# Meta states, first scores and first chunk keys placed between the output gate's five projections, with four weight splits after them

## The chip, the cores and the metric

One core of a Trainium2 chip runs the whole program. Its engines are TensorE (PE in the rows; its weight loads are PEld), VectorE (DVE), ScalarE (ACT), GpSimd (POOL) and SyncE (SP), each with its own in-order instruction stream; they meet at semaphores. The metric is the device time of one execution in microseconds (us), lower is better.

## The reference

Two layers of a streaming encoder over 512 tokens and 16 learned meta tokens, width 1024. Layer 0 mixes tokens by windowed attention, layer 1 by gated linear attention (GLA); each mixer is followed by a mixture of experts (MoE). Everything of this case lies in the GLA mixer of layer 1:

```python
def gla_mixer(h, w_in, w_gate_up, b_gate, norm_g, w_out):
    proj = h @ w_in                       # q, k (512 wide), v, r (1024 wide), g_low (16)
    log_a = log_sigmoid(g_low @ w_gate_up + b_gate) / GLA_TAU
    b_cum = cumsum(log_a, within chunks of 64)
    q_dec, k_inv = q * DK**-0.5 * exp(b_cum), k * exp(-b_cum)
    k_end = k * exp(b_last - b_cum)
    a = where(causal, q_dec @ k_inv.T, 0)          # in each chunk and head
    # over the chunks: o_n = q_dec @ state + a @ v;  state = dec * state + k_end.T @ v
    o = o * rsqrt(mean(o * o) + RMS_EPS)
    return (o * norm_g * silu(r)) @ w_out
```

There are 4 heads with keys of 128 and values of 256. The 16 meta tokens come first, so they make the state with which the first chunk of real tokens starts.

## The kernel before, in words

All streams are written out by hand; nothing is scheduled by a tool. A place in the program is thus a place in the code of one engine, and the order between engines is set by semaphores.

**Weights.** A weight unit is 128x1024 float32 (512 KB). SyncE loads units into a ring of 8 raw buffers, ScalarE copies each to a rounded high part (`split_hi`), VectorE subtracts to a low part (`split_lo`), and TensorE multiplies with three matmuls for each product (`three`, lines 2015 to 2017). A raw buffer is free for the next load once its `split_lo` is done (`lo_done`). Units `U_GR` (8 of them) are the weights of the output gate r, `U_GO` (8) those of the output projection, `U_MOE1` those of the following MoE.

**The output gate.** r is made in eight pieces of 128 tokens by 512 columns. `g_project(m + 11, ...)` on TensorE makes a piece in PSUM bank 6 or 7 with 24 matmuls; `r_gate(m)` on ScalarE applies Silu into `zrow`, `r_norm(m)` on VectorE multiplies by the norm's gain, and `store_r(m)`, issued by ScalarE, writes the piece to the DRAM scratch `r_d`. Pieces 0 to 4 are made in a row, pieces 5 to 7 inside the first three steps of the recurrence.

**What the recurrence needs first.** TensorE transposes the meta keys of the four heads (line 2387, bank 0), ScalarE copies them to SBUF (line 1242, `rbuf`), and TensorE makes the meta state of each head from them (line 2393, banks 1 and 5 in turn); VectorE scales each into `state` (line 1903). VectorE's `keys_to_end(n)` makes the keys decayed to the chunk's end (lines 1874 to 1879). `g_scores(n)` on TensorE makes scores and turned keys of step n (lines 2404 to 2412); `causal_scores(n)` on VectorE masks them into `at_sb` (lines 1890 to 1895) and `k_tokens(n)` on ScalarE copies the turned keys (line 1247).

**The recurrence.** Eight steps, step n being tile n // 2 and one pair of heads. `g_step(n)` on TensorE makes the outputs (lines 2426 and 2427) and the state's update (line 2435), then calls `g_scores(n + 1)`; steps 0 to 2 are followed by a projection of the gate. It begins with a wait for `causal_scores(n)` (`at_done`) and, from step 1, for ScalarE's copy of the outputs of the step before (`o_copied`). On VectorE a step is: the state's update (line 1957), `causal_scores(n + 1)`, `keys_to_end(n + 2)`, and in steps 2, 4 and 6 the gating of a finished tile (`g_gate`, line 1918), which waits for the tile's r to be read back from `r_d` into `rbuf` by GpSimd's queue (lines 778, 799). GpSimd's load for tile 0 waits for `sb_done` (all four states) and for pieces 0 and 4 in `r_d`.

**The order around the change.** Before, TensorE makes the five pieces 0 to 4, then the meta keys, then the four meta states, then `g_scores(0)`, then the steps. ScalarE gates five pieces, then splits `U_GO` 0 to 3, and only then copies the meta keys. VectorE treats five pieces, then splits the same four units, and only then makes the first keys, the states and the first masked scores.

Of the kernel before, what the change touches and what calls it, by code (L numbers as in the profile page):

```python
# [18 lines left out]
ACT = mybir.ActivationFunctionType  # L19
X = mybir.AxisListType.X  # L20

P = 128
D = 1024
KD = D // P
SEQ = 512
META = 16
L = SEQ + META
TILES = SEQ // P
# [17 lines left out]
GH = 4  # L46
# [20 lines left out]
U_GR = U_GL + 10  # L67
U_GO = U_GR + 8
# [4 lines left out]
def build_trunk(nc, x, meta_tokens, attn_w_in, attn_sinks, attn_w_out, gla_w_in, gla_w_gate_up, gla_b_gate,  # L73
# [3 lines left out]
    with ctx:  # L77
# [25 lines left out]
        ident = sb("ident", [P, P], F32)  # L103
# [80 lines left out]
        rbuf = halves[:, 2, 1, :]  # L184
# [9 lines left out]
        kinv = take(GH * L).rearrange("p (h n) -> p h n", h=GH)  # L194
# [7 lines left out]
        bank = ctx.enter_context(nc.psum_tensor("bank", [P, 8, 512], F32))  # L202
# [195 lines left out]
        dec_done = sem("dec_done")  # L398
# [6 lines left out]
        kt_full = sem("kt_full")  # L405
# [521 lines left out]
        def _(act):  # L927
# [16 lines left out]
            def split_hi(u):  # L944
                s = u % RING
                act.wait_ge(raw_landed[s], 16 * (u // RING + 1))
                if u >= RING:

                    unit_used(act, (u | 1 if gate_up_unit(u) else u) - RING)
                nc.scalar.activation(split_unit(w_hi, u), raw_unit(u), ACT.Copy).then_inc(hi_done, 1)  # L950
# [10 lines left out]
            u = 0  # L961
# [235 lines left out]
            def store_r(m):  # L1197
                act.wait_ge(r_ready, m + 1)
                act.dma_start(r_d[cols(m % 4), 512 * (m // 4):512 * (m // 4) + 512], r_piece(m)
                              ).then_inc(r_stored[m % 4], 16)  # L1200
# [27 lines left out]
            def r_gate(m):  # L1228
                act.wait_ge(gv_full, m + 11)
                if m >= 4:  # L1230
                    act.wait_ge(r_stored[m % 4], 16)
                nc.scalar.activation(r_piece(m), bank[:, 6 + (m + 1) % 2, :], ACT.Silu).then_inc(gv_out, 1)

            for m in range(TILES + 1):
                r_gate(m)
                if m:
                    store_r(m - 1)
            for u in range(U_GO, U_GO + 4):
                split_hi(u)

            act.wait_ge(kt_full, 1)
            nc.scalar.activation(rbuf[0:META, 0:GH * P], bank[0:META, 0, :], ACT.Copy).then_inc(ktok_done, 1)

            def k_tokens(n):

                act.wait_ge(kt_full, n + 2)
                nc.scalar.activation(ktok, bank[:, 5, 0:2 * P].rearrange("p (b n) -> p b n", b=2),
                                     ACT.Copy).then_inc(ktok_done, 1)

            def g_copy(what, t):  # L1250
                m = gtp_at[(what, t)]
# [9 lines left out]
                act.wait_ge(h3_ready, t + 1)  # L1261
                act.dma_start(h3_d[cols(t), :], zrow[:, t % 2, :]).then_inc(h_stored[t % 2], 16)

            k_tokens(0)
            for n in range(GM):
                t, heads = pair(n)
                act.wait_ge(go_full, n + 1)
# [54 lines left out]
        def _(dve):  # L1322
# [10 lines left out]
            def split_lo(u):  # L1333
                dve.wait_ge(hi_done, u + 1)
                nc.vector.tensor_tensor(split_unit(w_lo, u), raw_unit(u), split_unit(w_hi, u).bitcast(F32),  # L1335
                                        ALU.subtract).then_inc(lo_done, 1)
# [10 lines left out]
            u = 0  # L1347
# [509 lines left out]
            def r_norm(m):  # L1857
                dve.wait_ge(gv_out, 11 + m)
                nc.vector.tensor_tensor(r_piece(m), r_piece(m), gb[:, 0, 512 * (m // 4):512 * (m // 4) + 512],
                                        ALU.mult).then_inc(r_ready, 1)  # L1860

            for m in range(TILES + 1):
                r_norm(m)
            for u in range(U_GO, U_GO + 4):
                split_lo(u)

            def keys_to_end(n):

                t, heads = pair(n)
                hs = slice(heads[0], heads[1] + 1)  # L1870
                if n:

                    dve.wait_ge(kt_full, n + 1)
                mark(nc.vector.tensor_tensor(kend[:, :, 0:3:2, :],
                                             kinv[:, hs, cols(t)].rearrange("p h (c n) -> p h c n", c=2),
                                             dec[:, hs, 2 * t:2 * t + 2].unsqueeze(3).to_broadcast([P, 2, 2, CHUNK]),
                                             ALU.mult))
                settle()
                nc.vector.tensor_tensor(kend[:, :, 1, :], kend[:, :, 0, :],
                                        dec[:, hs, 2 * t + 1:2 * t + 2].to_broadcast([P, 2, CHUNK]),  # L1880
                                        ALU.mult).then_inc(kend_done, 1)

            def causal_scores(n):
                t, heads = pair(n)
                hs = slice(heads[0], heads[1] + 1)
                dve.wait_ge(kt_full, n + 2)
                for c in range(2):
                    r = slice(c * CHUNK, (c + 1) * CHUNK)
                    mask = causal[r, r].bitcast(mybir.dt.uint16).unsqueeze(1).to_broadcast([CHUNK, 2, CHUNK])
                    nc.vector.copy_predicated(at_sb[r, :, r], mask,  # L1890
                                              bank[r, 0, 0:2 * P].rearrange("p (b n) -> p b n", b=2)[:, :, r])
                nc.vector.tensor_copy(at_sb[0:CHUNK, :, CHUNK:P],
                                      bank[0:CHUNK, 0, 2 * P:3 * P].rearrange("p (b n) -> p b n", b=2))
                late = qdec[:, hs, t * P + CHUNK:t * P + P]
                nc.vector.tensor_tensor(late, late, dec[:, hs, 2 * t:2 * t + 1].to_broadcast([P, 2, CHUNK]),
                                        ALU.mult).then_inc(at_done, 1)

            dve.wait_ge(dec_done, GH)
            keys_to_end(0)
            for h in range(GH):  # L1900

                dve.wait_ge(um_full, h + 1)
                nc.vector.tensor_scalar(state[:, h, :], bank[:, (1, 5)[h % 2], 0:DV], dec[:, h, GCH:], None,
                                        ALU.mult).then_inc(sb_done, 1)
            causal_scores(0)
            keys_to_end(1)

            def g_var():
                nc.vector.tensor_scalar(ssq[:, 1, :], ssq[:, 0, :], 1.0 / DV, RMS_EPS, ALU.mult,
# [82 lines left out]
        def _(pe):  # L1992
# [386 lines left out]
                                         xT_hi[:, k, n], xT_lo[:, k, n], k == 0, k == KD - 1)  # L2379
                    last.then_inc(qk_full, 1)  # L2380

            for m in range(TILES + 1):
                g_project(m + 11, m % 4, U_GR + 4 * (m // 4))

            pe.wait_ge(dec_done, GH)
            for h in range(GH):
                last = nc.tensor.transpose(bank[0:META, 0, h * P:(h + 1) * P], kinv[:, h, SEQ:L], ident[:])
            last.then_inc(kt_full, 1)
            pe.wait_ge(ktok_done, 1)
            for h in range(GH):  # L2390
                if h >= 2:
                    pe.wait_ge(sb_done, h - 1)
                nc.tensor.matmul(bank[:, (1, 5)[h % 2], 0:DV], rbuf[0:META, h * P:(h + 1) * P],
                                 vm[:, h * DV:(h + 1) * DV], start=True, stop=True).then_inc(um_full, 1)
# [91 lines left out]
                                            start=(k == 0), stop=(k == KD - 1))  # L2486
                last.then_inc(lg_full, 1)

            g_scores(0)
            pe.wait_ge(prm[3], 16 * 7)  # L2490
            for n in range(GM):
                g_step(n)
# [49 lines left out]
```

## Time and profile before

| | us |
|---|---|
| median of 3 runs | 985.2 |
| lowest and highest of them | 984.38, 988.4 |
| the profiled execution's own time | 987.19 |
| its span, first to last instruction | 985.4 |
| TensorE busy in the span | 820.4 (83%) |
| VectorE busy | 659.8 (67%) |
| ScalarE busy | 509.1 (52%) |
| GpSimd busy | 153.9 (16%) |

The times in the rows are microseconds from the start of the span; the profiled execution took 1.8 us more than its span, at its two ends. "PEclk" is the granted TensorE clock, where 1.00 is 2.4 GHz and 0.50 is 1.2 GHz. The span has six parts in time: attention, the first MoE, the GLA projections, the recurrence with the output projection, routing, and the second MoE. The change lies between 589 us, where the first gate piece begins, and 642 us, where step 1 of the recurrence begins.

### The profile page before, as it was taken

The numbers are of one execution on the slowest core, as the hardware profiler recorded it, in microseconds if no ns is written. First come the engines' busy times: TensorE is split into PE (matmuls) and PEld (weight loads), VectorE is DVE, ScalarE is ACT, GpSimd is POOL, SyncE is SP. The second block draws the span as 40 slices with busy tenths as digits, with TensorE's granted clock in tenths as the row PEclk, the third lists the DMA queues.
The fourth block names the chain that finished last, engine by engine and source line by source line (L and its number), as shares of the span: only waits on it lengthen the run. The fifth ranks groups of instructions, "written<-read, shape, count | busy, mean of one in ns | idle before, by whom it ended". The sixth has DMA issues, their size and how long they took to land.

```text
span 985.4 us, 13562 instructions
## 1 busy us (share of the span) xinstructions
PE 820.4 (83%) x4700; PEld 689.4 (70%) x4700; DVE 659.8 (67%) x1186; ACT 509.1 (52%) x786; POOL 153.9 (16%) x158
## 2 busy tenths in 40 slices
PE   5999798989459999984999999698984699999930
PEld 4999677767348777772888998587873587777710
DVE  5415776674839889897774541446758398888768
ACT  5223555554248788883125651244332488888610
POOL 1400001212212222310000000001332122232100
PEclk7999799989669999996999999799996699999955
DMA  9932100101829999998306222216228299999451
GB/s 282 243 102 70 44 1 26 44 1 60 284 88 319 372 363 371 366 367 278 117 31 205 77 83 75 96 54 225 65 76 293 87 333 364 369 365 361 179 198 64
DMA packets 75519, 182.15 MB, mean 185 GB/s; under 512 B 11584, under 2 KB 31248, under 8 KB 75456
## 3 DMA queue, kind: packets, MB, share of 16 engines
q1 hardware_dynamic: 57440, 136.40, 40.0%
q0 software_dynamic: 13824, 32.04, 9.3%
q10 hardware_dynamic: 4192, 12.91, 3.4%
q8 instruction: 35, 0.57, 0.2%
q14 instruction: 28, 0.23, 0.1%
HBM read 170.42 MB, written 27.39 MB: 201 GB/s over the span
## 4 chain that ended last, share of the span: by engine, by line
PE 50%; DMA 21%; DVE 19%; issue 5%; ACT 4%; SPq 0%; ACTq 0%; DVEq 0%; POOL 0%; POOLq 0%
DMA w_raw<-in_moe_w_gate_dram 15%; PE bank L2015 13%; PE bank L2017 12%; PE bank L2016 12%; DVE w_lo L1566 3%; PE bank L2102 2%; DVE w_lo L1335 1%; ACT xT_hi L1066 1%; DMA arena<-y_d 1%; ACT w_hi L1053 1%; DMA arena<-r_d 1%; DMA y_d<-arena,idx 1%; DVE zrow L1491 1%; PE bank L2205 1%; PE bank L2139 1%
## 5 line engine op out<-in xcount | busy, mean ns | idle before, releaser
L2015 PE MATMUL bank<-w_hi,xT_hi 128*128 128x512 f32 (+1 forms) x712 | 289.5, 407 | 9.4 <-DVE xT_lo L1686 4.7
L2017 PE MATMUL bank<-w_lo,xT_hi 128*128 128x512 f32 (+1 forms) x712 | 278.7, 391 | 0.0
L2016 PE MATMUL bank<-w_hi,xT_lo 128*128 128x512 f32 (+1 forms) x712 | 278.3, 391 | 0.0
L1566 DVE TENSOR_TENSOR w_lo<-w_raw,w_hi 128x1024 fp32r<-128x1024 f32 x182 | 216.8, 1220 | 8.2 <-ACT w_hi L1053 7.7
L1053 ACT ACTIVATE w_hi<-w_raw 128x1024 fp32r<-128x1024 f32 x182 | 189.8, 1059 | 32.5 <-DMA w_raw<-in_moe_w_gate_dram 17.8
L2015 PEld LDWEIGHTS bank<-w_hi,xT_hi 128*128 128x128 f32 x712 | 138.1, 194 | 38.2 <-DVE xT_lo L1686 5.5
L2017 PEld LDWEIGHTS bank<-w_lo,xT_hi 128*128 128x128 f32 x712 | 136.9, 192 | 29.1
L2016 PEld LDWEIGHTS bank<-w_hi,xT_lo 128*128 128x128 f32 x712 | 137.6, 193 | 24.5
L1335 DVE TENSOR_TENSOR w_lo<-w_raw,w_hi 128x1024 fp32r<-128x1024 f32 x64 | 81.4, 1316 | 57.8 <-ACT w_hi L950 57.8
L2015 PE MATMUL bank<-xT_hi,w_hi 128*128 128x264 f32 x304 | 87.9, 289 | 3.2 <-DVE xT_lo L1341 2.5
L2017 PE MATMUL bank<-xT_lo,w_hi 128*128 128x264 f32 x304 | 87.5, 288 | 0.0
L2016 PE MATMUL bank<-xT_hi,w_lo 128*128 128x264 f32 x304 | 86.9, 286 | 0.0
L1686 DVE TENSOR_TENSOR xT_lo<-bank,xT_hi 128x1024 fp32r<-128x1024 f32 x32 | 39.2, 1225 | 54.4 <-ACT xT_hi L1066 54.4
L725 POOL DMA_INDIRECT y_d<-arena,idx x30 | 39.6, 1321 | 223.1 <-ACT arena L1072 214.5
L950 ACT ACTIVATE w_hi<-w_raw 128x1024 fp32r<-128x1024 f32 x64 | 64.2, 1048 | 19.6 <-PE bank L2017 17.2
L2015 PEld LDWEIGHTS bank<-xT_hi,w_hi 128*128 128x128 f32 x304 | 58.2, 192 | 5.4 <-DVE xT_lo L1341 2.9
L2016 PEld LDWEIGHTS bank<-xT_hi,w_lo 128*128 128x128 f32 x304 | 58.5, 193 | 0.0
L2017 PEld LDWEIGHTS bank<-xT_lo,w_hi 128*128 128x128 f32 x304 | 58.2, 191 | 0.0
L2205 PE MATMUL bank<-ident,arena 128*128 128x128 f32 x256 | 36.1, 287 | 13.4 <-DMA arena<-h_d,idx 12.4
L2205 PEld LDWEIGHTS bank<-ident,arena 128*128 128x128 f32 x256 | 34.7, 195 | 17.1 <-DMA arena<-h_d,idx 12.9
L701 POOL DMA_INDIRECT arena<-h_d,idx x32 | 37.4, 1170 | 51.6 <-PE bank L2205 24.4
L1066 ACT ACTIVATE xT_hi<-bank 128x1024 fp32r<-128x1024 f32 x32 | 32.4, 1012 | 23.6 <-PE bank L2205 23.6
(271 smaller groups left out, 1056.2 us busy)
## 6 DMA issues: line engine op xcount, KB each, us to landing
w_raw<-in_moe_w_gate_dram SPq DMA_DIRECT2D x64, 512.0 KB, 10.0
w_raw<-in_moe_w_up_dram SPq DMA_DIRECT2D x64, 512.0 KB, 10.2
w_raw<-in_moe_w_down_dram SPq DMA_DIRECT2D x64, 512.0 KB, 9.1
w_raw<-in_gla_w_in_dram SPq DMA_DIRECT2D x24, 512.0 KB, 7.3
arena<-y_d SPq DMA_DIRECT2D x16, 512.0 KB, 7.5
w_raw<-in_attn_w_in_dram SPq DMA_DIRECT2D x12, 512.0 KB, 7.4
h_d<-zrow ACTq DMA_DIRECT2D x10, 512.0 KB, 2.8
w_raw<-in_attn_w_out_dram SPq DMA_DIRECT2D x8, 512.0 KB, 9.4
```

What stands on the lines that cost most here:

```text
L701: pool.indirect_dma_start(xg[:, b % 2, :], None, src, bass.IndirectOffsetOnAxis(ap=idx[:, 0, b:b + 1].bitcast(U32), axis=0), bounds_check= ...
L725: pool.indirect_dma_start(y_d[l], bass.IndirectOffsetOnAxis(ap=idx[:, 1, b:b + 1].bitcast(U32), axis=0), ysb[:, b % 2, :], None, bounds_ch ...
L950: nc.scalar.activation(split_unit(w_hi, u), raw_unit(u), ACT.Copy).then_inc(hi_done, 1)
L1053: nc.scalar.activation(split_unit(w_hi, u0 + r), raw_unit(u0 + r), ACT.Copy).then_inc(hi_done, 1)
L1066: nc.scalar.activation(xT_hi[:, :, c], ps_t[:, :, :], ACT.Copy).then_inc(x_hi_done, 1)
L1335: nc.vector.tensor_tensor(split_unit(w_lo, u), raw_unit(u), split_unit(w_hi, u).bitcast(F32), ALU.subtract).then_inc(lo_done, 1)
L1566: nc.vector.tensor_tensor(split_unit(w_lo, u), raw_unit(u), split_unit(w_hi, u).bitcast(F32), ALU.subtract).then_inc(lo_done, 1)
L1686: nc.vector.tensor_tensor(xT_lo[:, :, c], ps_t[:, :, :], xT_hi[:, :, c].bitcast(F32), ALU.subtract).then_inc(x_lo_done, 1)
L2015: nc.tensor.matmul(acc, a_hi, b_hi, start=first, stop=False)
L2016: nc.tensor.matmul(acc, a_lo, b_hi, start=False, stop=False)
L2017: return nc.tensor.matmul(acc, a_hi, b_lo, start=False, stop=last)
L2205: last = nc.tensor.transpose(ps_t[:, k, :], xg[:, b % 2, k:D:KD], ident[:])
```

## The change

Five orders of work are new; no instruction's shape, no buffer and no transfer is another.

- TensorE: the transposes of the meta keys stand behind gate piece 0, the meta states of heads 0 and 1 behind piece 1, of heads 2 and 3 behind piece 2, and `g_scores(0)` behind piece 3. Piece 4 is followed by step 0 at once.
- ScalarE: the copy of the meta keys follows `r_gate(0)`, and `k_tokens(0)` follows `store_r(2)`. `r_gate(4)` and the four splits of `U_GO` come after that.
- VectorE: `keys_to_end(0)` comes first; then `r_norm(0)`, `r_norm(1)`, states 0 and 1, `r_norm(2)`, states 2 and 3, `r_norm(3)`, `causal_scores(0)`, `keys_to_end(1)`, `r_norm(4)`, and the four `split_lo` last.
- The wait for `dec_done` on TensorE and the one for `ktok_done` move with their work, the latter ahead of each head.
- SyncE's and GpSimd's streams are the same.

```diff
@@ ScalarE @@
-            for m in range(TILES + 1):
-                r_gate(m)
-                if m:
-                    store_r(m - 1)
-            for u in range(U_GO, U_GO + 4):
-                split_hi(u)
-
-            act.wait_ge(kt_full, 1)
-            nc.scalar.activation(rbuf[0:META, 0:GH * P], bank[0:META, 0, :], ACT.Copy).then_inc(ktok_done, 1)
...
+            for m in range(TILES + 1):
+                r_gate(m)
+                if m == 0:
+                    act.wait_ge(kt_full, 1)
+                    nc.scalar.activation(rbuf[0:META, 0:GH * P], bank[0:META, 0, :], ACT.Copy).then_inc(ktok_done, 1)
+                else:
+                    store_r(m - 1)
+                if m == TILES - 1:
+                    k_tokens(0)
+            for u in range(U_GO, U_GO + 4):
+                split_hi(u)
...
-            k_tokens(0)
@@ VectorE @@
-            for m in range(TILES + 1):
-                r_norm(m)
-            for u in range(U_GO, U_GO + 4):
-                split_lo(u)
-
...
-            dve.wait_ge(dec_done, GH)
-            keys_to_end(0)
-            for h in range(GH):
+            def first_state(h):
 
                 dve.wait_ge(um_full, h + 1)
                 nc.vector.tensor_scalar(state[:, h, :], bank[:, (1, 5)[h % 2], 0:DV], dec[:, h, GCH:], None,
                                         ALU.mult).then_inc(sb_done, 1)
+
+            keys_to_end(0)
+            r_norm(0)
+            for m in range(1, 3):
+                r_norm(m)
+                first_state(2 * m - 2)
+                first_state(2 * m - 1)
+            r_norm(3)
             causal_scores(0)
             keys_to_end(1)
+            r_norm(4)
+            for u in range(U_GO, U_GO + 4):
+                split_lo(u)
@@ TensorE @@
-            for m in range(TILES + 1):
-                g_project(m + 11, m % 4, U_GR + 4 * (m // 4))
-
-            pe.wait_ge(dec_done, GH)
-            for h in range(GH):
-                last = nc.tensor.transpose(bank[0:META, 0, h * P:(h + 1) * P], kinv[:, h, SEQ:L], ident[:])
-            last.then_inc(kt_full, 1)
-            pe.wait_ge(ktok_done, 1)
-            for h in range(GH):
+            def meta_keys():
+
+                pe.wait_ge(dec_done, GH)
+                for h in range(GH):
+                    last = nc.tensor.transpose(bank[0:META, 0, h * P:(h + 1) * P], kinv[:, h, SEQ:L], ident[:])
+                last.then_inc(kt_full, 1)
+
+            def meta_state(h):
+
+                pe.wait_ge(ktok_done, 1)
                 if h >= 2:
                     pe.wait_ge(sb_done, h - 1)
...
-            g_scores(0)
+            for m in range(TILES + 1):
+                g_project(m + 11, m % 4, U_GR + 4 * (m // 4))
+                if m == 0:
+                    meta_keys()
+                elif m < 3:
+                    meta_state(2 * m - 2)
+                    meta_state(2 * m - 1)
+                elif m == 3:
+                    g_scores(0)
             pe.wait_ge(prm[3], 16 * 7)
```

On TensorE, before, from the last three matmuls of piece 4 (lines 2015 to 2017) to the end of step 0's outputs: meta keys (2387), meta states (2393), scores of step 0 (2404 to 2412), step 0 (2426 on).

```order
L2015 MATMUL bank<-w_hi,xT_hi 128x512
L2016 MATMUL bank<-w_hi,xT_lo 128x512
L2017 MATMUL bank<-w_lo,xT_hi 128x512
L2387 MATMUL bank<-ident,arena 16x128 x4
L2393 MATMUL bank<-arena 128x256 x4
L2404 MATMUL bank<-arena 128x128 x2
L2408 MATMUL bank<-arena 128x64 x2
L2412 MATMUL bank<-ident,arena 128x128 x2
L2426 MATMUL bank<-arena 128x256
L2427 MATMUL bank<-arena 128x256
```

On TensorE in the changed program, the same end of piece 4 (its lines are now 2020 to 2022) and what follows it: step 0 (2432, 2433, 2441) and the scores of step 1 (2410 to 2418).

```order
L2020 MATMUL bank<-w_hi,xT_hi 128x512
L2021 MATMUL bank<-w_hi,xT_lo 128x512
L2022 MATMUL bank<-w_lo,xT_hi 128x512
L2432 MATMUL bank<-arena 128x256
L2433 MATMUL bank<-arena 128x256
L2432 MATMUL bank<-arena 128x256
L2433 MATMUL bank<-arena 128x256
L2441 MATMUL bank<-arena 128x256 x2
L2410 MATMUL bank<-arena 128x128 x2
L2414 MATMUL bank<-arena 128x64 x2
L2418 MATMUL bank<-ident,arena 128x128 x2
```

The 14 matmuls of meta keys, meta states and first scores that stood between piece 4 and step 0 have gone to the four seams ahead of it.

On VectorE, before, from the five gate pieces (1859) over the four splits (1335), first keys (1874, 1879), four states (1903), first masked scores (1890 to 1895) and second keys to the state's update of step 0 (1957).

```order
L1859 TENSOR_TENSOR zrow<-zrow,gb 128x512 x5
L1335 TENSOR_TENSOR w_lo<-w_raw,w_hi 128x1024 x4
L1874 TENSOR_TENSOR arena<-arena 128x2x2x64
L1879 TENSOR_TENSOR arena<-arena 128x2x64
L1903 TENSOR_SCALAR arena<-bank,arena 128x256 x4
L1890 COPY_PREDICATED arena<-causal,bank 64x2x64 x2
L1892 COPY arena<-bank 64x2x64
L1895 TENSOR_TENSOR arena<-arena 128x2x64
L1874 TENSOR_TENSOR arena<-arena 128x2x2x64
L1879 TENSOR_TENSOR arena<-arena 128x2x64
L1957 SCALAR_TENSOR_TENSOR arena<-arena,bank 128x256 x2
```

On VectorE in the changed program, from gate piece 2 (now line 1860) on: states (1897), masked scores (1886 to 1891), keys (1870, 1875), splits (1336), the state's update of step 0 (1962).

```order
L1860 TENSOR_TENSOR zrow<-zrow,gb 128x512
L1897 TENSOR_SCALAR arena<-bank,arena 128x256 x2
L1860 TENSOR_TENSOR zrow<-zrow,gb 128x512
L1886 COPY_PREDICATED arena<-causal,bank 64x2x64 x2
L1888 COPY arena<-bank 64x2x64
L1891 TENSOR_TENSOR arena<-arena 128x2x64
L1870 TENSOR_TENSOR arena<-arena 128x2x2x64
L1875 TENSOR_TENSOR arena<-arena 128x2x64
L1860 TENSOR_TENSOR zrow<-zrow,gb 128x512
L1336 TENSOR_TENSOR w_lo<-w_raw,w_hi 128x1024 x4
L1962 SCALAR_TENSOR_TENSOR arena<-arena,bank 128x256 x2
```

The four splits stood ahead of the states and the masked scores; they now stand behind both, and directly ahead of step 0's update.

## Rows read from the trace of the kernel before

**Rows 1.** The page's busy times by engine, and the granted clock in 40 slices.

```profile
PE 820.4 (83%) x4700; PEld 689.4 (70%) x4700; DVE 659.8 (67%) x1186; ACT 509.1 (52%) x786; POOL 153.9 (16%) x158
...
PEclk7999799989669999996999999799996699999955
```

**Rows 2.** Stretches: us, busy of PE, PEld, DVE, ACT, POOL (x instructions), PEclk, DMA share, GB/s.

```profile
614.00:616.40 2.40, 2.40 (x13) 1.89 (x12) 0.00 (x0) 0.00 (x0) 0.00 (x0) 1.00 0.00 0
...
618.00:620.00 2.00, 0.00 (x0) 0.00 (x0) 1.96 (x2) 2.00 (x4) 0.00 (x0) 1.00 0.01 2
...
624.00:626.00 2.00, 1.85 (x4) 0.94 (x4) 0.71 (x3) 0.00 (x0) 0.00 (x0) 0.50 0.85 283
...
632.00:634.00 2.00, 2.00 (x6) 1.55 (x6) 0.00 (x0) 0.00 (x0) 0.00 (x0) 0.50 0.00 0
...
636.00:638.00 2.00, 2.00 (x14) 1.78 (x13) 1.77 (x7) 1.12 (x5) 0.00 (x0) 1.00 0.00 0
```

**Rows 3.** PE in order of time: start, us, line, shapes, records, [idle before, releaser].

```profile
616.26 0.60 PE L2387 MATMUL bank<-ident,arena 128*16 128x128 f32 x4
621.37 1.52 PE L2393 MATMUL bank<-arena 16*128 16x256 f32 x4 [4.50 <-ACT arena L1242]
623.78 2.07 PE L2393 MATMUL bank<-arena 16*128 16x256 f32 x4 [0.90 <-DVE arena L1903]
626.52 1.20 PE L2404 MATMUL bank<-arena 128*128 128x128 f32 x4 [0.67 <-DVE arena L1903]
...
630.28 1.19 PE L2426 MATMUL bank<-arena 128*128 128x256 f32 x2 [1.39 <-DVE arena L1895]
```

**Rows 4.** The chain that ended last, in order of time: start, us, what.

```profile
616.20 0.24 PE bank L2017
616.46 0.33 ACT zrow L1232
...
636.81 0.23 PE bank L2015
...
642.30 0.43 PE bank L2426 x2
...
644.89 0.44 PE bank L2404 x4
...
645.96 0.23 PE bank L2015
...
651.44 0.43 PE bank L2426 x2
...
660.58 0.87 PE bank L2452 x8
```

**Rows 5.** ACT in order of time, behind gate piece 4.

```profile
616.96 3.88 ACT L950 ACTIVATE w_hi<-w_raw 128x1024 fp32r<-128x1024 f32 x4
620.74 0.57 ACT L1242 ACTIVATE arena<-bank 16x512 f32<-16x512 f32 x1
```

**Rows 6.** DVE in order of time: behind piece 4, then one step's update and masked scores.

```profile
618.04 4.63 DVE L1335 TENSOR_TENSOR w_lo<-w_raw,w_hi 128x1024 fp32r<-128x1024 f32 x4 [0.25 <-ACT w_hi L950]
622.59 0.42 DVE L1874 TENSOR_TENSOR arena<-arena 128x256 f32<-128x256 f32 x1
...
658.08 1.67 DVE L1918 SCALAR_TENSOR_TENSOR arena<-arena 128x256 f32<-128x256 f32 x4
...
665.06 0.87 DVE L1957 SCALAR_TENSOR_TENSOR arena<-arena,bank 128x256 f32<-128x256 f32 x2
...
666.97 0.42 DVE L1874 TENSOR_TENSOR arena<-arena 128x256 f32<-128x256 f32 x1
```

**Rows 7.** The later pause, from the chain: r of tile 1 read back, then its gating.

```profile
671.56 10.40 DMA arena<-r_d
682.05 1.68 DVE arena L1918 x4
```

**Rows 8.** The queues of POOL and SP: r of tile 0, and the first MoE load.

```profile
644.92 0.54 POOL L778 DMA_DIRECT2D arena<-r_d  x1 [127.21 <-DMA r_d<-zrow]
...
619.29 0.33 SPq L556 DMA_DIRECT2D w_raw<-in_moe_w_gate_dram  x1
```

## The prediction

> **What bounds the kernel now.** I read the page first: TensorE is busy 83% of the span, and no other engine over 67% [rows 1], so the question for an edit of order is where TensorE stands still, and what ends that. The stretches around the place of the change come next: TensorE is full until 616.4, has nothing in 618 to 620, and then works at a granted clock of 0.50, that is 1.2 GHz, which is back at 1.00 only in the stretch from 636 [rows 2]. The clock fell after the engine had stood still, not while it was working.
>
> TensorE in order of time names what it waited for: 4.50 us for ScalarE's copy of the meta keys (L1242), then 0.90, 0.67 and 1.39 us for VectorE, 7.46 us in all [rows 3]. ScalarE was late with that copy because four weight splits stood ahead of it, 616.96 to 620.74, and VectorE began its first keys only at 622.59, behind its own four splits [rows 5, 6]. Both engines had the time before: in 614 to 616.4 neither did anything [rows 2]. The chain of waits runs through just this place, from the end of gate piece 4 over ScalarE and VectorE back to TensorE [rows 4]. So the time is on the path, and it can be had by order alone.
>
> **The sum.** I take two fixed points on TensorE. Piece 4 ends at 616.20 + 0.24 = 616.44. The gate piece behind step 0 begins at 636.81 [rows 4]. Between them lie 20.37 us, in which TensorE does five things: meta keys, meta states, scores of step 0, step 0, scores of step 1. The change leaves the five things and takes away the waits; three of the five then lie ahead of the end of piece 4, which is later by what they take.
>
> What they take at full clock:
> - Step 0: like step 1, from 642.30 to 644.89, 2.59 us [rows 4].
> - Scores, twice: like those of step 2, from 644.89 to the next piece at 645.96, 1.07 us each with the seam to the projection, 2.14 together [rows 4].
> - Meta keys: four transposes. Eight transposes take 0.87 in the chain [rows 4], so 0.44. (The row itself has 0.60 with the last one's end [rows 3].)
> - Meta states: four matmuls of 256 columns with 16 rows of weights. The trace has them only after the pause: four records, two heads, in 2.07 us at half clock [rows 3, 2]. One float32 matmul of 256 columns is two records and 0.43 us at full clock [rows 4]; the 16 rows do not change the columns that are streamed, so I take 0.43 each, 1.72. The upper bound is the half-clock row, 4 x 1.04 = 4.1.
>
> Together 2.59 + 2.14 + 0.44 + 1.72 = 6.89 us in place of 20.37: **13.5 us off**, step 1 at 628.8 in place of 642.30. Of this 7.5 us are the waits and 6.0 what the low clock and its seams cost. Bounds of the term: with the upper price of the meta states 2.4 less, and up to 1 more for four new seams to a projection at 0.23 us, the distance from the end of the last scores (636.19 + 0.39, in the chain) to the projection that the 1.07 already holds once; so 10.1 at worst. There is nothing on the other side but fractions.
>
> **What the moved work must now hide behind.** Each item stands ahead of its use by a projection of 5.5 us (645.96 to 651.44 [rows 4]).
> - The meta keys' copy on ScalarE, 0.57 us, is due one whole piece later. The states (0.48 us each on VectorE) have a piece each, `k_tokens(0)` and the first masked scores have piece 4. TensorE's new waits for `ktok_done` and `sb_done` should all be met on arrival, and nothing is queued behind them that was not there before. The gate pieces have two banks and do not run short: a projection needs the bank of two pieces before.
> - The splits, 4 on each engine, are no longer ahead of the first step but beside it. This is the one tight place. With piece 4 ending at 619.67 (616.44 + 0.44 + 1.72 + 1.07), ScalarE gates it and ends its splits 4.3 us later, at 624.0, as before (616.44 to 620.74 [rows 5]), and the copy of step 0's outputs is there by 624.6. VectorE ends its splits 6.15 us after the piece, as before (616.44 to 622.59 [rows 6]), at 625.8; then it has the state's update of step 0 and the masked scores of step 1, 1.9 us (665.06 to 666.97 [rows 6]), which ends at 627.7. Step 1 wants them at 628.8 (619.67 + 9.14, the distance of steps 1 and 2, 642.30 to 651.44 [rows 4]). So the cover is 1.1 us. If it is gone, each us too many is a us of the gain.
> - Weight loads. The splits free raw buffers, on which SyncE's loads for the next MoE wait; the first was issued at 619.29 [rows 8], now some 3.2 us later. These units are split only after the recurrence, so this costs nothing by itself. They now come nearer to the store of piece 4 and GpSimd's read of tile 0's r, issued at 644.92 and used at 658.08 [rows 8, 6]. Even at the 10.4 us that a crowded read takes [rows 7] it lands 2.8 us ahead of use.
>
> **Does the gain last to the end?** From step 1 on every stream has the order of before. The later pause, where the read of tile 1's r takes 10.40 us among weight loads and ends the wait of VectorE's gating at 682.05 [rows 7], depends on pieces 3 and 7 being stored and on tile 0 being gated, all behind step 1; its rivals for the queue are freed by splits in step 3. All of it moves together. I find no event behind 642 that waits for something that does not move. So I let the whole 13.5 us arrive at the end: the profiled execution goes from 987.19 to 973.7. That execution was 2.0 us above the median of the three runs, so on the median it is 985.2 - 13.5 = **971.7 us**. About 0.5%, 4.9 us, is what a measurement of this kernel can tell from no change.
>
> **The rivals.**
> *The cover is too short.* Step 1 waits for the masked scores behind VectorE's splits. For: 1.1 us of cover rests on rows from another place. Against: nothing new runs beside VectorE there. Price: 1 to 3 us of waiting, and should the clock fall again as after the 4.50 us wait, about 3 more. Gain 8 to 12, likeliest 11, giving 974.2. Chance 14%.
> *The later pause takes the gain.* The read of tile 1's r would end where it did, by transfers that do not move. It would leave at most nothing of the gain, 985.2, within 0.5% of before. Against it stands that each transfer in it is released by moved work. That the changed order does not come about (a wait at a seam that gives back the idle time) ends at the same figure. Chance 5%.
> *The low clock comes back at the seams: slower.* The short float32 matmuls between the pieces would make the granted clock fall in the middle of the projections, where before only a stand-still did. Four projections of 5.48 us and 6.9 us of short work at half clock cost 28.8 us more, less the 13.5: 1000.5. It decides from 13.5 us of full-clock work done at 0.50. Against: steps 1 to 3 have the same mixture of projections and short matmuls, and the chain shows the same period twice, 9.14 us from 642.30 to 651.44 and again to 660.58, where the next short work starts [rows 4]; that is the full-clock price. Chance 4%.
> In the Trainium skill, "TensorE: Matmul & The Clock Gate", section "A second HAM failure mode: psum-queue depth-cycling", a kernel that went from PSUM bank to bank between groups of matmuls is told to have idled briefly at each and to have lost and regained its clock again and again. This change adds four such places, so by that page the 1000.5 would be the figure to expect, and by the rows of steps 1 and 2 the 971.7. The trace does not agree with that rule here: steps 1 and 2 go over five banks in the same manner, at the full-clock period.
> *More than the sum.* The 10.40 us read of tile 1's r is a matter of which packets it meets [rows 7]; if it meets fewer after the move, up to 5 us more go, to 966.7 at best. Chance 7%.
>
> **The numbers.** The forecast 971.7 has 70%, with a range of its own from 970 to 974 (sum 13.5, less 2 for price and seams, and the runs' own scatter). The short cover takes 14%, more than the sum 7%, the absorbed gain 5%, the low clock 4%. From 968.5 to 977.0 the range holds the forecast, nearly all of the short cover and half of the greater gain, some 8 in 10 and a little over; the absorbed gain and the low clock are left out. Faster by over 0.5%: 0.91. Within 0.5%: 0.05. Slower by over 0.5%: 0.04.
>
> **What would show it.** In the profile after, TensorE has no wait of over 1 us between the first gate piece and step 3, and a clock of 1.00 over that whole stretch; meta states stand at 0.43 us a head; step 1 starts near 628.8; the four splits on VectorE run beside step 0 and are followed at once by the update; the pause before the gating of tile 1 is still there, some 13.5 us earlier. The prediction is wrong if TensorE waits ahead of step 1 for VectorE, if the clock shows 0.50 between two pieces, or if the start of the second MoE has moved by less than step 1 has.

## The result, and the profile after

| | median us | lowest, highest | ratio to the kernel before, 95% interval |
|---|---|---|---|
| before, 4 runs | 984.79 | 984.03, 988.4 | |
| changed, 4 runs | 975.26 | 973.25, 977.12 | 0.9896 [0.9873, 0.9919] |
| changed, again, 5 runs | 972.78 | 971.95, 974.87 | 0.987 [0.9846, 0.9895] |
| changed, a third time, 6 runs | 973.03 | 969.88, 976.09 | 0.988 [0.9851, 0.9909] |

The changed kernel is faster by 1.0 to 1.3%, some 10 to 13 us. The first set gives 975.26, 3.6 us above the forecast of 971.7. That is inside the stated range, 968.5 to 977.0, but above the 970 to 974 that the forecast claimed for itself; the two later sets lie 1.1 and 1.3 us above it, inside both. The profiled execution took 975.71 us, with a span of 974.0.

First the stretches of the changed kernel that answer to [rows 2], with the same columns.

```profile
614.00:616.40 2.40, 2.40 (x17) 2.18 (x16) 1.11 (x3) 0.98 (x2) 0.00 (x0) 1.00 0.29 109
618.00:620.00 2.00, 2.00 (x10) 1.65 (x10) 0.00 (x0) 0.00 (x0) 0.00 (x0) 1.00 0.04 8
624.00:626.00 2.00, 2.00 (x14) 1.77 (x13) 2.00 (x2) 2.00 (x4) 0.00 (x0) 1.00 0.44 145
632.00:634.00 2.00, 2.00 (x16) 1.86 (x15) 0.90 (x3) 0.63 (x2) 0.00 (x0) 1.00 0.43 167
```

TensorE is busy throughout, and the granted clock is 1.00 where it stood at 0.50. In time order its short work has no wait left, against 7.46 us in [rows 3]:

```profile
595.08 0.60 PE L2391 MATMUL bank<-ident,arena 128*16 128x128 f32 x4
601.08 1.13 PE L2399 MATMUL bank<-arena 16*128 16x256 f32 x4
607.81 1.13 PE L2399 MATMUL bank<-arena 16*128 16x256 f32 x4
614.45 0.60 PE L2410 MATMUL bank<-arena 128*128 128x128 f32 x4
...
620.99 0.59 PE L2432 MATMUL bank<-arena 128*128 128x256 f32 x2
...
630.12 0.59 PE L2432 MATMUL bank<-arena 128*128 128x256 f32 x2
```

These are the meta keys, two states and two states, the first scores, step 0 and step 1, with a gate piece of 5.48 us between each and the next. The same view puts step 1 of the kernel before at 642.14 and the start of its first gate piece at 589.04; here that piece starts at 589.62. So from the first piece to step 1 it was 53.10 us and is 40.50: **12.6 us less**, where the sum said 13.5. (The chain below gives the same instructions starts some 0.16 us later than this view.) The chain, which [rows 4] showed to run over ScalarE and VectorE here, stays on TensorE and shows what the two pairs of states cost:

```profile
595.25 0.44 PE bank L2391 x4
...
601.15 1.06 PE bank L2399 x4
...
607.88 1.06 PE bank L2399 x4
...
621.15 0.43 PE bank L2432 x2
...
630.28 0.43 PE bank L2432 x2
```

VectorE, against [rows 6]: gate piece 4 (L1860), the four splits (L1336), the update of step 0 (L1962), and the masked scores of step 1 (L1886 to L1891).

```profile
621.82 0.69 DVE L1860 TENSOR_TENSOR zrow<-zrow,gb 128x512 f32<-128x512 f32 x1 [4.05 <-ACT zrow L1232]
622.76 4.64 DVE L1336 TENSOR_TENSOR w_lo<-w_raw,w_hi 128x1024 fp32r<-128x1024 f32 x4 [0.25 <-ACT w_hi L950]
627.31 0.87 DVE L1962 SCALAR_TENSOR_TENSOR arena<-arena,bank 128x256 f32<-128x256 f32 x2
...
629.01 0.29 DVE L1891 TENSOR_TENSOR arena<-arena 128x128 f32<-128x128 f32 x1
629.22 0.42 DVE L1870 TENSOR_TENSOR arena<-arena 128x256 f32<-128x256 f32 x1
```

The scores are ready at about 629.2, when the next instruction starts, and step 1 begins on the chain at 630.28: a cover of 1.1 us, as worked out ahead, or 0.9 by the start in time order, 630.12.

Then the later pause. GpSimd's queue, beside [rows 8] and [rows 7]: the first load behind the recurrence's piece 7, the read of tile 1's r, and two marks further on.

```profile
653.42 0.53 POOL L782 DMA_DIRECT2D gb<-in_ln_g_dram  x1 [17.95 <-DVE zrow L1860]
...
659.76 0.53 POOL L799 DMA_DIRECT2D arena<-r_d  x1
...
691.81 0.57 POOL L793 DMA_DIRECT2D arena<-r_d  x1 [3.16 <-DVE arena L1923]
...
701.83 2.67 POOL L665 TENSOR_TENSOR zrow<-zrow,gb 128x1024 f32<-128x1024 f32 x1 [3.22 <-ACT zrow L942]
```

and the same marks of the kernel before:

```profile
665.44 0.53 POOL L782 DMA_DIRECT2D gb<-in_ln_g_dram  x1 [19.99 <-DVE zrow L1859]
...
703.67 0.57 POOL L793 DMA_DIRECT2D arena<-r_d  x1 [3.04 <-DVE arena L1918]
...
712.44 2.67 POOL L665 TENSOR_TENSOR zrow<-zrow,gb 128x1024 f32<-128x1024 f32 x1 [1.97 <-ACT zrow L942]
```

The differences are 12.0 (12.6, less the 0.6 by which the profiled execution was late at its first gate piece), 11.9, and then only 10.6. Between the last two marks 1.25 us are lost. They were lost on TensorE, further ahead: there its clock differs. In the kernel before, the pause ended like this (columns as in [rows 2]):

```profile
682.00:684.00 2.00, 0.22 (x1) 0.22 (x2) 1.67 (x4) 0.00 (x0) 0.00 (x0) 0.85 0.00 0
684.00:686.00 2.00, 2.00 (x10) 1.91 (x10) 0.00 (x0) 0.21 (x1) 0.53 (x1) 0.50 0.27 51
686.00:688.00 2.00, 2.00 (x9) 1.69 (x8) 1.15 (x2) 0.81 (x1) 0.00 (x0) 0.80 0.56 217
```

and in the changed one like this:

```profile
670.00:672.00 2.00, 0.20 (x1) 0.20 (x2) 1.67 (x4) 0.00 (x0) 0.00 (x0) 0.70 0.00 0
672.00:674.00 2.00, 2.00 (x10) 1.91 (x10) 0.00 (x0) 0.19 (x1) 0.53 (x1) 0.50 0.30 63
674.00:676.00 2.00, 2.00 (x6) 1.64 (x5) 1.14 (x1) 0.83 (x1) 0.00 (x0) 0.50 0.53 205
676.00:678.00 2.00, 2.00 (x7) 1.59 (x7) 1.97 (x4) 0.60 (x1) 0.00 (x0) 0.59 0.01 2
```

The pause is the same, the low clock behind it longer by about 3 us. On the chain, TensorE's work from the end of the pause to the next projection takes 7.60 us (671.80 to 679.40) where it took 6.22 (683.78 to 690.00), 1.4 us more. The start of the second MoE, by GpSimd's first indexed read of `h_d` for it (the first gather), shows the loss too, before and after:

```profile
764.57 1.06 POOL L701 DMA_INDIRECT arena<-h_d,idx  x1 [8.98 <-DVE idx L1656]
```

```profile
754.15 1.06 POOL L701 DMA_INDIRECT arena<-h_d,idx  x1 [8.99 <-DVE idx L1657]
```

It moved by 10.42 us, and step 1 by 12.02 (642.14 to 630.12). Whether the changed order makes that low clock longer is one question for the runs below.

### The profile page after: what moved, and what is told of

It is laid out like the page before. It is cut to its first block, busy times and chain, and to the rows that moved or that the text cites. A ratio compares the mean times of both kernels' runs of the same rounds, so it can differ in the third digit from the quotient of the medians.

```text
span 974.0 us, 13564 instructions
## 1 busy us (share of the span) xinstructions
PE 815.0 (84%) x4700; PEld 685.2 (70%) x4700; DVE 658.3 (68%) x1186; ACT 509.3 (52%) x786; POOL 154.2 (16%) x158
## 4 chain that ended last, share of the span: by engine, by line
PE 51%; DMA 20%; DVE 19%; issue 5%; ACT 4%; SPq 0%; ACTq 0%; DVEq 0%; POOL 0%; POOLq 0%
DMA w_raw<-in_moe_w_gate_dram 15%; PE bank L2020 13%; PE bank L2022 13%; PE bank L2021 13%; DVE w_lo L1567 3%; PE bank L2107 2%; ACT xT_hi L1066 1%; DMA arena<-y_d 1%; PE bank L2210 1%; DMA arena<-r_d 1%; DVE arena L1417 1%; DVE zrow L1492 1%; PE bank L2144 1%; DMA y_d<-arena,idx 1%; DVE ln_st L1483 1%
## 5 line engine op out<-in xcount | busy, mean ns | idle before, releaser
L1336 DVE TENSOR_TENSOR w_lo<-w_raw,w_hi 128x1024 fp32r<-128x1024 f32 x64 | 81.5, 1317 | 56.9 <-ACT w_hi L950 56.8
L2210 PE MATMUL bank<-ident,arena 128*128 128x128 f32 x256 | 35.7, 285 | 12.6 <-DMA arena<-h_d,idx 12.2
L665 POOL TENSOR_TENSOR zrow<-zrow,gb 128x1024 f32<-128x1024 f32 (+1 forms) x7 | 17.0, 2426 | 172.2 <-ACT zrow L942 172.2
## 6 DMA issues: line engine op xcount, KB each, us to landing
w_raw<-in_moe_w_up_dram SPq DMA_DIRECT2D x64, 512.0 KB, 10.2
```

Source lines behind the costliest of these rows:

```text
L2210: last = nc.tensor.transpose(ps_t[:, k, :], xg[:, b % 2, k:D:KD], ident[:])
```

## The experiments

Each kernel was timed beside the kernel before on the same chip. "Local" is the time on TensorE from the start of the meta keys to the start of step 1 in the profiled execution, where the order of before is kept; it is 642.14 - 616.26 = 25.88 us in the kernel before.

**The changed kernel again.**

> The changed kernel again, with more rounds. Theory (waits of 7.5 us and low-clock work gone, all of it arriving at the end but for the length of the later low-clock stretch): 10 to 13 us under the kernel before, a low clock of 2 to 7 us behind the later pause, different in length from execution to execution. Rival (the changed order itself costs time later): the same loss behind step 4 in every execution, gain below 9.

Measured 972.78 us, ratio 0.987 [0.9846, 0.9895], 12.8 us less. From the meta keys at 594.00 to step 1 at 629.04 it took 35.04 us, to the hundredth what the first execution took (595.08 to 630.12). The low clock behind the pause was long again, and the last two marks lay 9.90 us apart (690.87 and 700.77), against 8.77 in the kernel before. The second MoE's first gather moved by 11.49 us, step 1 by 13.10.

**And a third time.**

> The changed kernel once more, beside the next one. Theory: 10 to 13 us under the kernel before, its start of the first meta keys anywhere in 594 to 596 and its low clock behind the later pause 3 to 6 us long.

Measured 973.03 us, ratio 0.988 [0.9851, 0.9909]. This time the marks lie 8.68 us apart (691.56 and 700.24), and the clock behind the pause is back earlier, as in the kernel before:

```profile
672.00:674.00 2.00, 2.00 (x10) 1.91 (x9) 0.00 (x0) 0.33 (x1) 0.44 (x1) 0.50 0.38 98
674.00:676.00 2.00, 2.00 (x10) 1.73 (x9) 1.27 (x2) 0.78 (x2) 0.00 (x0) 0.86 0.45 172
```

The second MoE's first gather moved by 12.23 us, step 1 by 11.89. So the rival of the same loss behind step 4 in every execution falls. The length of that low clock differs between executions of one and the same kernel, and is worth 1.2 us. Of the kernel before there is one profile, so whether the long one is rarer there is not known. The first meta keys, ahead of which nothing differs, started at 595.08, 594.00 and 595.21 in the three: another us of scatter that comes from earlier stages.

**Only the splits moved.**

```diff
 (ScalarE; VectorE's four split_lo move likewise, behind keys_to_end(1))
-            for u in range(U_GO, U_GO + 4):
-                split_hi(u)
             act.wait_ge(kt_full, 1)
...
             k_tokens(0)
+            for u in range(U_GO, U_GO + 4):
+                split_hi(u)
```

> The kernel before with one part of the change: ScalarE and VectorE put the four splits behind the first keys, states and masked scores; TensorE keeps all of that behind gate piece 4. Theory: the 4.50 us wait shrinks to about 0.7 and the masked scores leave 1.3, four short waits of 3 to 3.5 us in all, the clock stays at 1.00, the gate piece behind step 0 begins 10 to 11 us earlier, and the gain is about 9. Rival (only the work between the projections helps): gain under 4.

Measured 980.04 us, ratio 0.994 [0.9922, 0.9959]: 5.9 us less, where 9 was expected. Local: 615.51 to 635.72, 20.21 us, 5.7 less. The waits shrank as expected, but the clock did not hold. TensorE in order of time, with its waits in brackets:

```profile
615.51 0.60 PE L2386 MATMUL bank<-ident,arena 128*16 128x128 f32 x4
616.83 1.13 PE L2392 MATMUL bank<-arena 16*128 16x256 f32 x4 [0.72 <-ACT arena L1239]
618.15 1.84 PE L2392 MATMUL bank<-arena 16*128 16x256 f32 x4 [0.19 <-DVE arena L1900]
620.66 1.19 PE L2403 MATMUL bank<-arena 128*128 128x128 f32 x4 [0.67 <-DVE arena L1900]
...
624.42 1.19 PE L2425 MATMUL bank<-arena 128*128 128x256 f32 x2 [1.40 <-DVE arena L1892]
```

and its granted clock in three stretches of it:

```profile
618.00:620.00 2.00, 1.84 (x4) 0.93 (x4) 0.97 (x3) 0.00 (x0) 0.00 (x0) 0.60 0.00 0
...
624.00:626.00 2.00, 1.58 (x4) 1.34 (x5) 1.97 (x5) 2.00 (x3) 0.00 (x0) 0.50 0.04 8
628.00:630.00 2.00, 2.00 (x13) 1.83 (x12) 2.00 (x4) 0.60 (x1) 0.00 (x0) 0.84 0.94 221
```

No wait is over 1.4 us, yet the clock is at 0.50 for some 10 us: the 0.60 of the first stretch puts the fall at about 618.4, the 0.84 of the last the return at about 628.6. When it fell, only the waits of 0.72 and 0.19 us lay behind it. Moving the splits is worth a little under half of the gain; in these runs the rest came only with the short work between projections.

**The changed order, splits ahead of the first masked scores.**

```diff
             r_norm(3)
+            r_norm(4)
+            for u in range(U_GO, U_GO + 4):
+                split_lo(u)
             causal_scores(0)
             keys_to_end(1)
-            r_norm(4)
-            for u in range(U_GO, U_GO + 4):
-                split_lo(u)
```

> The changed kernel with one part undone on VectorE: the four splits stand ahead of the first masked scores again, TensorE's order is the new one. Theory: step 0 waits for the masked scores some 7 us behind gate piece 4, the clock falls to 0.50 in it, and 9 to 11 of the 12.6 us are lost: 1 to 4 us under the kernel before. Rival (the place on TensorE is what counts): within 3 us of the changed kernel.

Measured 982.79 us, ratio 0.9976 [0.996, 0.9993], 2.4 us under the kernel before (by the ratio) and 10.0 over the changed one of the same set. One line says it: step 0 waits where the changed kernel has none.

```profile
628.06 1.19 PE L2432 MATMUL bank<-arena 128*128 128x256 f32 x2 [7.51 <-DVE arena L1891]
```

From the meta keys at 594.50 to step 1 at 639.53 it is 45.03 us, 9.99 more than the 35.04: the local loss and the measured one agree. The new order on TensorE and ScalarE, and of the first keys and states on VectorE, keeps a fifth of the gain (2.6 of 12.6 us) while VectorE's splits stand in the way.

**The kernel before, TensorE busy in the long wait.**

```diff
             last.then_inc(kt_full, 1)
+            pe.wait_ge(gv_out, 14)
+            for k in range(20):
+                nc.tensor.matmul(bank[:, 6, :], xT_hi[:, k % KD, 0:P], w_hi[:, (U_GR + 4) % RING, 0:512], start=True,
+                                 stop=True)
             pe.wait_ge(ktok_done, 1)
```

> The kernel before with 20 more matmuls of 512 columns, whose result nobody uses, in TensorE's wait for the meta keys' copy (4.5 us of work in a wait of 4.50 us). All waits stay. Theory: the clock stays at 1.00 through the place, the moved work takes 6.9 us and not 12.9, and the kernel is 4 to 6 us faster than before. Rival (the low clock there costs nothing, since the work hides behind VectorE): no difference.

Measured 984.14 us, ratio 0.9977 [0.996, 0.9994], 2.3 us less (by the ratio) where 4 to 6 was expected; local 618.34 to 643.28, 24.94 us, 0.9 less. The 20 matmuls filled the wait, and the clock fell all the same:

```profile
624.00:626.00 2.00, 0.71 (x4) 0.31 (x2) 1.97 (x5) 0.00 (x0) 0.00 (x0) 0.90 0.71 180
```

The 0.90 puts the fall at about 625.6, in the first of the waits left, of 1.28 us; 0.67 and 1.39 us followed. From the meta keys to step 0 it is 14.02 us (618.34 to 632.36), as in the kernel before (616.26 to 630.28): the states were faster, and VectorE, behind its splits, gave nothing of it on. So the rival is right for that part.

**The kernel before, TensorE busy in all waits there.** The same matmuls as `fill(n)`, 21 ahead of the first state, 6 and 2 ahead of the third and fourth, 3 ahead of the first scores, 6 ahead of step 0.

```diff
+            pe.wait_ge(gv_out, 14)
...
+            fill(21)
             pe.wait_ge(ktok_done, 1)
             for h in range(GH):
                 if h >= 2:
+                    fill((6, 2)[h - 2])
                     pe.wait_ge(sb_done, h - 1)
...
```

> The kernel before with 38 matmuls of 512 columns, whose result nobody uses, in all of TensorE's waits at the place: 21 ahead of the first meta state, 6 and 2 ahead of the third and fourth, 3 ahead of the first scores, 6 ahead of step 0. All orders and waits of before stay. With 20 in the first wait alone the clock fell some 7 us later all the same. Theory (the clock falls where short work and waits follow one another, and what it costs is the work at half speed on the way to the masked scores): the clock stays at 1.00, the gate piece behind step 0 begins 5 to 6 us earlier than in the kernel before, and the time is 5 to 6 us less. Rival (the low clock is a matter of the 16-row matmuls themselves): the clock falls again, gain under 3.

Measured 982.0 us, ratio 0.9973 [0.9954, 0.9991], 2.7 us less (by the ratio). The clock was 1.00 in every stretch of the place, as in this one:

```profile
624.00:626.00 2.00, 2.00 (x7) 0.88 (x6) 0.51 (x2) 0.00 (x0) 0.00 (x0) 1.00 0.97 375
```

So the 16-row matmuls do not bring it down by themselves, and the rival is out in that form. Whether the clock falls sooner beside them than it would beside full ones, as it did behind two short waits in the run with only the splits moved, no run shows. Yet local is 616.17 to 638.59, 22.42 us, only 3.5 less, not 5 to 6. VectorE shows what took the place of the low clock: it still begins the keys at 622.50, behind its splits, and the masked scores at 628.11, where the kernel before had them at 622.59 and 628.93.

```profile
622.50 0.42 DVE L1874 TENSOR_TENSOR arena<-arena 128x256 f32<-128x256 f32 x1
...
628.11 0.61 DVE L1890 COPY_PREDICATED arena<-causal,bank 64x128 f32<-64x128 uint16 x2 [1.47 <-PE bank L2422]
```

While the order of before stands, full clock saves 3.5 us: 0.8 up to step 0 (616.17 to 629.38, 13.21 in place of 14.02) and 2.7 from there to step 1. Most of what it saves ahead of step 0 is waited for again (the filling overshoots the waits by some tenths, too).

**The cover of step 1.** Copies of one subtraction of 128x1024 behind VectorE's splits in the changed kernel, one and three.

```diff
             for u in range(U_GO, U_GO + 4):
                 split_lo(u)
+            for _ in range(3):
+                mark(nc.vector.tensor_tensor(gb[:, 1, :], gb[:, 0, :], gb[:, 0, :], ALU.subtract))
+                settle()
```

> The changed kernel with one more subtraction of 128x1024 on VectorE behind the four splits (about 1.25 us, its result goes to a part of the gain buffer that nobody reads before it is loaded again). Theory (cover of about 1.1 us for the masked scores of step 1): the scores come 0.1 to 0.2 us too late, no difference in time, within 1 us of the changed kernel. Rival (no cover is left): 1.2 us and the clock's fall with it, 3 us slower.

> The changed kernel with three such subtractions, about 3.8 us. Theory: step 1 waits 2.6 to 2.8 us for the masked scores; 2.7 us slower if the clock holds as in the full-clock stretch around it, up to 4 if it falls. Rival (VectorE's work there is hidden anyway, cover over 3.8 us): no difference from the changed kernel.

With one, 972.15 us, ratio 0.986 [0.984, 0.988]: no difference from the changed kernel, whose ratios were 0.987 to 0.990 in other sets, and step 1 waits 0.34 us. With three, 977.61, ratio 0.992 [0.9899, 0.9941], 5.5 over the kernel with one in the same set, where at most 4 was expected. Step 1 of the two, in this order:

```profile
630.69 0.70 PE L2435 MATMUL bank<-arena 128*128 128x256 f32 x2 [0.34 <-DVE arena L1891]
```

```profile
633.41 1.22 PE L2435 MATMUL bank<-arena 128*128 128x256 f32 x2 [2.85 <-DVE arena L1891]
```

The three subtractions took 3.73 us, the wait is 2.85, and the clock fell behind it (0.50 in 634 to 636), which made the work of step 1, from its start to the next scores, 4.34 us (633.41 to 637.75) in place of 2.59 (630.12 to 632.71): a wait of 2.85 us cost about 4.6. Between the two kernels the time from the first scores to step 2 differs by 4.15 us (29.54 and 25.39); the other 1.3 of the 5.5 were not traced.

**The later pause.** GpSimd reads tile 1's r as soon as it may, no longer behind loads that wait for piece 7; on the changed kernel and on the one before.

```diff
             pool.dma_start(rbuf, r_d[0:P, :]).then_inc(r_landed, 16)
+            pool.wait_ge(gated, 1)
+            pool.wait_ge(r_stored[1], 32)
+            pool.dma_start(rbuf, r_d[cols(1), :]).then_inc(r_landed, 16)
             pool.wait_ge(r_ready, 8)
...
-                if t < 2:
+                if t == 1:
                     pool.wait_ge(gated, t + 1)
                     pool.dma_start(rbuf, r_d[cols(t + 1), :]).then_inc(r_landed, 16)
```

> The changed kernel with one wait at the later pause taken away: GpSimd issues the read of tile 1's r as soon as tile 0 is gated and pieces 1 and 5 are stored, ahead of the loads of the next gains and residual rows, which wait for piece 7. Theory (the later pause of TensorE, 4.1 us, and 5 to 6 us of low clock behind it are a matter of this read): pause and low clock go, 6 to 7 us under the changed kernel, about 966. Rival (something else is late there too, the weight splits or the gains): under 2 us.

> The kernel before with the same early read. Theory (the two places are independent, and all of the gain at the first one moves the second): 5 to 7 us under the kernel before, the same as on the changed kernel. Rival (the change's gain is partly a matter of the later pause): a difference of over 3 us between the two.

> The changed kernel with the early read of tile 1's r once more, beside the changed kernel. Theory: 4 to 7 us under the changed kernel, 15 to 19 under the kernel before. Rival (the difference seen before was scatter): under 2 us.

On the changed kernel: 967.61 us, ratio 0.9808 [0.9785, 0.983], and again, beside the changed kernel's 973.03, 965.24, ratio 0.9814 [0.9778, 0.9849]. On the kernel before: 980.52, ratio 0.9954 [0.9937, 0.9971], 4.5 us less, a little under the 5 to 7 expected. In the changed kernel the read is issued at 647.42 instead of 659.76, and TensorE's turn of tile 1 no longer waits:

```profile
647.42 0.53 POOL L781 DMA_DIRECT2D arena<-r_d  x1 [12.89 <-DVE arena L1926]
```

```profile
666.92 1.03 PE L2461 MATMUL bank<-ident,arena 128*128 128x128 f32 x8
```

The granted clock is 1.00 in every microsecond from 652 to 692, so the pause and the low clock behind it are both a matter of this read. The early read is worth 5 to 8 us on the changed kernel (967.61 against the 972.15 of the kernel with one subtraction more, in the same set; 965.24 against 973.03) and 4.5 on the kernel before. The intervals are too wide to say that these differ. The two places add up: 0.986 times 0.9954 is 0.9815, and 0.9808 and 0.9814 were measured. This version is some 18 us under the kernel before.

## Why the prediction was right, and where it was off

- **What bounds the place.** Right. The four splits on each engine ahead of the meta keys' copy and of the first keys held TensorE; with them behind, no wait is left between the first gate piece and step 1.
- **The sum.** Off by 0.9 us of 13.5, in the term that had no row at full clock. The meta states were put at 0.43 us a head, as for any 256 columns; the chain has 1.06 for two heads, and another 0.1 to 0.2 go at the change to the projection. The short works begin 6.00, 6.73, 6.64 and 6.54 us apart (595.08, 601.08, 607.81, 614.45, 620.99), and 5.48 of each is the projection: 0.52 + 1.25 + 1.16 + 1.06 = 3.99 us of short work where 3.23 was counted. That is 0.8 of the 0.9. The step that was off is the scaling: 256 columns with 16 rows were given the time of 256 columns with 128. The row that the prediction took as its upper bound had the right figure in it: 2.07 us for two heads at half clock [rows 3], halved, is 1.04, and the chain has 1.06. The bound, 2.4 and 1 less, held it with room.
- **The clock.** The forecast of 1.00 through the whole place was right. But the sentence that the clock "fell after the engine had stood still, not while it was working" holds in its first half only, even in the kernel before. These are two of its stretches that [rows 2] leaves out:

```profile
620.00:622.00 2.00, 0.64 (x3) 0.57 (x4) 2.00 (x3) 1.31 (x2) 0.00 (x0) 0.99 0.76 229
622.00:624.00 2.00, 1.10 (x4) 0.39 (x3) 1.97 (x5) 0.00 (x0) 0.00 (x0) 0.50 0.85 248
```

The clock was 1.00 through the 4.50 us wait and fell at about 622.0, when TensorE had been at work again since 621.37. With every wait at 1.4 us or less, and with the long wait filled, it fell too; it held when all waits were filled or when projections stood between the short works. Thus 7.5 us of waits and 6.0 of low clock make the right sum, but the two parts cannot be had one by one: full clock alone gave 3.5 locally, the splits' place alone 5.7, together with the new order on TensorE 12.6.
- **The Trainium skill's rule.** "TensorE: Matmul & The Clock Gate", section "A second HAM failure mode: psum-queue depth-cycling", tells of brief idling between groups of matmuls that costs the clock. In the changed kernel it does not happen, the clock is 1.00 and the 1000.5 did not come. In the kernel with only the splits moved the clock was at 0.50 among short groups with waits of 0.19 to 1.40 us, and there the trace agrees with the rule as far as brief idling goes.
- **The cover.** Right within 0.2 us: forecast 1.1, read as 1.1 from the chain and 0.9 in time order; an added subtraction of 1.22 us turned into 0.34 of waiting, which speaks for 0.9. The price put on too short a cover, about 3 us for the clock behind a wait of up to 3, was too high: 1.75 measured in step 1 behind a wait of 2.85. The first weight load for the next MoE was issued 4.7 us later than before (624.01 after 619.29), where 3.2 was worked out, and it did no harm: the gating of tile 0 began at 646.06, 12.0 us earlier than the 658.08 of [rows 6].
- **Does the gain last.** For the most part. All marks behind step 1 moved, and the read of tile 1's r kept its 10 us (10.22 after 10.40). But one of the signs that the prediction named for being wrong came up: the start of the second MoE moved by less than step 1 in two of the three profiles (10.42 against 12.02, 11.49 against 13.10; 12.23 against 11.89 in the third). The step behind it is "I find no event behind 642 that waits for something that does not move": it counted events and not the clock behind the later pause, which was low for a short time in the profile of before and in one of the changed kernel, and for a longer one in the other two. That is worth 1.2 us where it comes, and the third profile shows that it is no fixed cost of the order.
- **The rivals.** The slower one and the absorbed gain did not come, nor did a faster read of tile 1's r; the short cover came only when work was added. The time alone would not have told: 975.26 is nearer to the 974.2 of the short cover than to 971.7. The profile does, as step 1 has no wait.
- **The number.** 971.7 against 975.26, and 972.78 and 973.03 in the later sets; as a gain, 13.5 us against 10.2, 12.8 and 11.8 by the ratios. Of the 1.1 to 3.6 us between them, 0.9 is the mis-sized term; the rest is no larger than the scatter of the runs (3.9 us between the lowest and the highest of the first set) and was not taken apart further.

## What to carry to other kernels

Work that does not feed the next step, here weight splits for a stage 30 us ahead, belongs behind the short chain that does, on every engine that feeds it: with the splits moved on ScalarE and VectorE and TensorE's order left, 5.7 of 12.6 us came; with all of the change but VectorE's splits, 2.6. Short dependent work went best between long pieces of independent matmuls: here these hid its latency, and the clock stayed at 1.00. In pricing such a move, a wait and the low clock behind it are one item; and a queue that serves several purposes, as GpSimd's here, is worth reading for a transfer that waits behind another's condition.

## What the runs showed that was not expected

- The granted clock was at 0.50 for some 10 us in a stretch whose waits were 0.72, 0.19, 0.67 and 1.40 us, with short matmuls between them; it fell behind the first two.
- In the kernel before, the granted clock held through a wait of 4.50 us and fell some 0.6 us after it.
- Behind a pause of 4.1 us the low clock ended before 688 in one profile and not before 677 in another whose pause ended 12 us earlier, about 3 us more of it, and the two lengths occurred in executions of the same kernel; the difference is worth 1.2 us.
- VectorE's gating of a tile, four operations, takes 1.67 us in [rows 6] and 5.87 us where GpSimd's operations run beside it (two, from 701.83 on, of 2.67 and 2.40 us), in the changed kernel as in the one before:

```profile
701.38 5.87 DVE L1923 SCALAR_TENSOR_TENSOR arena<-arena 128x256 f32<-128x256 f32 x4
```

That stretch was left as it is; no run tried to take the two apart.
